# The SSD norm's squares, root and scaling behind the next gate's tanh, merge and product; its last transposes behind the first output projection

### Which function is being tuned?

```python
o = rmsnorm(o, gla_norm_g.reshape(GLA_HEADS, GLA_DV)).reshape(Bsz, L, GLA_V)
o = (o * jax.nn.silu(g.astype(f32))).astype(x.dtype)
...
y = y.reshape(Bsz, L, SSD_INNER) * jax.nn.silu(z.astype(f32))
y = rmsnorm(y.reshape(Bsz, L, SSD_GROUPS, SSD_INNER // SSD_GROUPS),
            ssd_norm_g.reshape(SSD_GROUPS, SSD_INNER // SSD_GROUPS)).reshape(Bsz, L, SSD_INNER).astype(x.dtype)

merged = jax.nn.sigmoid(gate_a) * (o @ w_br_gla) + jax.nn.sigmoid(gate_b) * (y @ w_br_ssd)
out = x + merged @ w_out
```

### Which lines change?

In stages 2 and 6, ScalarE's squares of `yx` and its copies to `hpad`, and GpSimd's mean and power, move to the next stage (3 and 7), behind that stage's tanh and merge. VectorE's product of stages 2 and 6 moves ahead of the SSD output's operations, and its scaling to `yg` in stages 3 and 7 moves behind that stage's product and convolution. The transposes of `yg` of a slice's second chunk, and the copy to `ygT`, move in the next dense phase from ahead of the input transposes to behind the first half of the output projection; the ring's order follows. The last pass without chunks keeps its products where they were.

```diff
--- before.py
+++ after.py
@@ -75,12 +75,12 @@
     for p in range(NSC + 2):
         if p < NSC:
             f += [("a", p), ("dt", p)]
-        if 1 <= p <= NSC:
-            t_.append(("yg", 2 * p - 1))
         if p == 1:
             f += [("s", "xcA"), ("s", "xcB")]
         if p + 1 < NSC:
             t_.append(("x", 2 * p + 2))
+        if 1 <= p <= NSC:
+            t_.append(("yg", 2 * p - 1))
         if p < NSC:
             f.append(("w2", p))
         if 2 <= p:
@@ -617,8 +617,6 @@
                     for ti in range(2):
                         i = proj_tok(bdt[:, ti, :], 2 * p + ti, C_DT, 8)
                     i.then_inc(*dtm.up(p))
-                if 1 <= p <= NSC:
-                    ssd_transpose(2 * p - 1)
                 if p == 1:
                     e.wait_ge(*p_act.at("xc"))
                     b = take("s", "xcA")
@@ -641,6 +639,8 @@
                     i.then_inc(*w2m.up(p))
                 if 2 <= p:
                     out_proj(p - 2, 0)
+                if 1 <= p <= NSC:
+                    ssd_transpose(2 * p - 1)
                 if p == NSC:
                     s_proj("gb0", C_GB, 512)
                     e.wait_ge(*p_dve.at("yT1"))
@@ -880,8 +880,6 @@
                 if p < NSC:
                     e.wait_ge(*amm_.at(p))
                     copy(alr[:, :], bank_of[("a", p)][0:16, 0:SC]).then_inc(*alrc.up(p))
-                if 1 <= p <= NSC:
-                    ssd_copy(2 * p - 1)
                 if 1 <= p and p + 1 < NSC:
                     norm_scale(2 * p + 3)
                 if p == 1:
@@ -923,6 +921,8 @@
                     if p == 1:
                         e.wait_ge(*p_act.at("ae"))
                         act(a_s, a_s, AF.Ln, bias=1.0).then_inc(*p_act.up("al"))
+                if 1 <= p <= NSC:
+                    ssd_copy(2 * p - 1)
                 if p < NSC:
                     e.wait_ge(*scan.at(p))
                     act(eb[:, :, :], bpos[:, :, :], AF.Exp, scale=-1.0 / 16).then_inc(*ebe.up(p))
@@ -1066,7 +1066,7 @@
                     if chunk and i % 4 == 1:
                         e.wait_ge(*sup.at(c, "mul"))
                         copy(S_bf[:, :, :], S_f[:, :, :]).then_inc(*scp.up(c))
-                    if chunk and i % 4 == 2:
+                    if chunk and i % 4 == 3:
                         e.wait_ge(*yzd.at(c))
                         if c:
                             e.wait_ge(*yrst.at(c - 1, "mean"))
@@ -1416,6 +1416,8 @@
                                 hs = slice(h * 128, (h + 1) * 128)
                                 ins = stt(og[:, hs], b[:, hs], sm[:, 8 + h:9 + h], gt[:, hs], ALU.mult, ALU.mult)
                             ins.then_inc(*ogd.up(c))
+                            if 1 <= p:
+                                gate_mul(p, i)
                             e.wait_ge(*ymm.at(c))
                             e.wait_ge(*xdd.at(c, 1))
                             tt(yx[:, :], bank_of[("y", c)][:, :], yx[:, :], ALU.add).then_inc(*yxd.up(c))
@@ -1429,19 +1431,19 @@
                             e.wait_ge(*hup.at(c, "mul"))
                             e.wait_ge(*hmm.at(c))
                             tt(hT_f[:, :, :], hT_f[:, :, :], bank_of[("h", c)][:, 0:256].rearrange("p (h q) -> p h q", h=4), ALU.add).then_inc(*hup.up(c, "add"))
-                        else:
-                            e.wait_ge(*yrst.at(c, "pow"))
-                            e.wait_ge(*yzd.at(c))
-                            if c:
-                                e.wait_ge(*ygt.at(c - 1))
-                            for g in range(2):
-                                gsl = slice(g * 256, (g + 1) * 256)
-                                ins = ts(yg[:, gsl], yx[:, gsl], sm[:, 12 + g:13 + g], None, ALU.mult)
-                            ins.then_inc(*ygd.up(c))
-                    if 1 <= p <= NSC:
+                    if 1 <= p <= NSC and (i % 4 != 2 or p == NSC):
                         gate_mul(p, i)
                     if i in (1, 3, 5) and p + 1 < NSC:
                         convolve(p + 1, i - 1)
+                    if p < NSC and i % 4 == 3:
+                        e.wait_ge(*yrst.at(c, "pow"))
+                        e.wait_ge(*yzd.at(c))
+                        if c:
+                            e.wait_ge(*ygt.at(c - 1))
+                        for g in range(2):
+                            gsl = slice(g * 256, (g + 1) * 256)
+                            ins = ts(yg[:, gsl], yx[:, gsl], sm[:, 12 + g:13 + g], None, ALU.mult)
+                        ins.then_inc(*ygd.up(c))
                     sample(p, i)
 
             for n, t in (("S_f", S_f), ("S_bf", S_bf), ("hT_f", hT_f), ("hpad", hpad), ("xbc", xbc_raw), ("qpad", qpad),
@@ -1574,17 +1576,17 @@
                         e.tensor_scalar(out=sm[:, 8:12], in0=ss[:, 8:12], scalar1=1.0 / 128, scalar2=EPS, op0=ALU.mult, op1=ALU.add).then_inc(*orst.up(c, "mean"))
                         e.wait_ge(*orst.at(c, "mean"))
                         e.tensor_tensor(out=sm[:, 8:12], in0=sm[:, 8:12], in1=negh[:, 0:1].broadcast_to([128, 4]), op=ALU.pow).then_inc(*orst.up(c, "pow"))
-                    if p < NSC and i % 4 == 2:
+                    if i == 7 and p + 2 < NSC:
+                        input_rstd(2 * p + 5)
+                    if 1 <= p <= NSC:
+                        merge(p, i)
+                    if p < NSC and i % 4 == 3:
                         e.wait_ge(*ysq.at(c))
                         if c:
                             e.wait_ge(*ygd.at(c - 1))
                         e.tensor_scalar(out=sm[:, 12:14], in0=ss[:, 12:14], scalar1=1.0 / 256, scalar2=EPS, op0=ALU.mult, op1=ALU.add).then_inc(*yrst.up(c, "mean"))
                         e.wait_ge(*yrst.at(c, "mean"))
                         e.tensor_tensor(out=sm[:, 12:14], in0=sm[:, 12:14], in1=negh[:, 0:1].broadcast_to([128, 2]), op=ALU.pow).then_inc(*yrst.up(c, "pow"))
-                    if i == 7 and p + 2 < NSC:
-                        input_rstd(2 * p + 5)
-                    if 1 <= p <= NSC:
-                        merge(p, i)
                     if i == 5 and p + 2 < NSC:
                         input_rstd(2 * p + 4)
                     if i == 6 and p + 1 < NSC:
```

### What does the profiler show before the change?

The page is one execution under the profiler, slowest core; times in us unless marked ns, Lnnn a source line. Parts: engine busy times, 40 slices in busy tenths (PEclk is TensorE's granted clock), DMA queues, the critical chain, the costliest instruction groups (busy, mean ns, idle before and its releaser), DMA issues.

```text
span 644.6 us, 14239 instructions; the slowest of 8 cores (638.8 to 644.6 us)
## 1 busy us (share of the span) xinstructions
PE 548.2 (85%) x4375; PEld 393.3 (61%) x4375; DVE 451.1 (70%) x997; ACT 348.1 (54%) x814; POOL 170.6 (26%) x268
## 2 busy tenths in 40 slices
PE   2629986998699878998799979997999988998994
PEld 1427545776377655677478757776577756673661
DVE  5157764779688987699569976898679957663333
ACT  4466667654746556555745673657565565342221
POOL 7012112532203231042203540335014221231322
PEclk9969995999699998999799989999899989998998
DMA  9999999401204002221213121411120201020401
GB/s 160 175 146 173 158 154 172 106 29 39 85 17 151 24 29 82 96 76 36 67 64 104 49 55 42 152 38 61 35 100 18 83 1 67 2 79 9 132 2 69
DMA packets 30506, 50.50 MB, mean 78 GB/s; under 512 B 5946, under 2 KB 17821, under 8 KB 30432
## 3 DMA queue, kind: packets, MB, share of 16 engines
q0 software_dynamic: 15664, 14.21, 17.4%
q1 hardware_dynamic: 14768, 35.38, 17.3%
HBM read 50.63 MB, written 13.26 MB: 99 GB/s over the span
## 4 chain that ended last, share of the span: by engine, by line
PE 52%; issue 13%; DVE 12%; ACT 10%; DMA 7%; POOL 3%; DVEq 1%; ACTq 0%; POOLq 0%; SPq 0%
PE pb L456 49%; DMA glas<-xn 4%; DMA w_in_bf<-w_in 3%; DVE caccs L1121 3%; DVE yx L1113 2%; DVE yx L1118 1%; DVE og L1121 1%; ACT sqj L797 1%; ACT L797 1%; DVE tg L1121 1%; PE pt L479 1%; POOL mrgT L1565 1%; ACT tg L797 1%; PE pt L610 1%; ACT decay L797 1%
## 5 line engine op out<-in xcount | busy, mean ns | idle before, releaser
L456 PE MATMUL pb<-xnT,w_in_bf 128*128 128x256 bf16 (+1 forms) x1728 | 211.1, 278 | 13.4 <-DMA w_in_bf<-w_in 8.1
L456 PEld LDWEIGHTS pb<-xnT,w_in_bf 128*128 128x128 bf16 (+1 forms) x1728 | 169.7, 99 | 47.7 <-issue 18.4
L456 PE MATMUL pb<-w_in_bf,xnT 128*128 128x512 bf16 (+1 forms) x512 | 96.8, 330 | 9.0 <-ACT tg L797 8.5
L1565 POOL TENSOR_TENSOR mrgT<-tg 128x256 bf16<-128x256 f32 x64 | 49.9, 780 | 137.5 <-DVE tg L1121 137.5
L1121 DVE SCALAR_TENSOR_TENSOR caccs<-xbc_raw,prm,caccs 128x256 f32<-128x256 f32 x144 | 67.9, 534 | 16.3 <-ACT caccs L797 16.1
L456 PE MATMUL pb<-wout,mrgT 128*128 128x512 bf16 x256 | 68.1, 427 | 1.9 <-POOL mrgT L1565 1.8
L456 PEld LDWEIGHTS pb<-w_in_bf,xnT 128*128 128x128 bf16 x512 | 40.3, 98 | 47.1 <-issue 13.4
L797 ACT ACTIVATE tg<-pb 128x512 f32<-128x512 f32 x64 | 38.1, 595 | 55.6 <-PE pb L456 43.3
L1121 DVE SCALAR_TENSOR_TENSOR tg<-tg,pb 128x512 f32<-128x512 f32 x64 | 43.7, 683 | 33.4 <-PE pb L456 27.4
L456 PEld LDWEIGHTS pb<-wout,mrgT 128*128 128x128 bf16 x256 | 26.8, 108 | 39.5 <-issue 18.7
L456 PE MATMUL pb<-ogT,wbrg 128*128 128x256 bf16 x256 | 38.4, 272 | 11.8 <-ACT tg L797 7.3
(11 more groups left out here) (226 smaller groups left out, 1001.7 us busy)
## 6 DMA issues: line engine op xcount, KB each, us to landing
xb<-xp SPq DMA_DIRECT2D x32, 512.0 KB, 5.0
w_in_bf<-w_in POOLq DMA_DIRECT2D x8, 1024.0 KB, 51.6
yp<-xb SPq DMA_DIRECT2D x16, 512.0 KB, 3.0
wout<-w_out POOLq DMA_DIRECT2D x2, 1024.0 KB, 66.1
w_in_bf<-w_in POOLq DMA_DIRECT2D x3, 512.0 KB, 26.8
ebn<-sgla SPq DMA_DIRECT2D x5, 256.0 KB
glas<-ebn SPq DMA_DIRECT2D x5, 256.0 KB
ebn<-sssm SPq DMA_DIRECT2D x5, 256.0 KB
```

Source lines behind the costliest of these rows:

```text
L456: return e.matmul(out, lhsT=lhsT, rhs=rhs, start=start, stop=stop)
L1565: e.tensor_tensor(out=mrgT[:, i, :], in0=tg[:, 0, :], in1=tg[:, 1, :], op=ALU.add).then_inc(*mrg.up(p - 1, i))
```

### What were the times without the change?

| | before |
|---|---|
| median of 3 runs | 644.27 us (643.25 to 645.4) |
| the profiled execution: its time, its span | 646.16 us, 644.6 us |
| spans of the 8 cores | 638.8 to 644.6 us |
| granted clock of the 8 cores, mean | 0.934 to 0.942 |
| PE busy | 548.2 us, 85% |
| DVE busy | 451.1 us, 70% |
| ACT busy | 348.1 us, 54% |
| POOL busy | 170.6 us, 26% |

### What was predicted before the run?

The prediction took TensorE as the engine to feed, its largest single wait being for gate tiles. Savings of 4 to 8 us over eight periods plus 1 to 2 us from the clock gave 637 us, 8 in 10 between 629 and 644.

### What happened to the run time?

Change in run time: +0.79%.

The changed kernel is slower: its runs over those of the kernel before give a ratio of 1.0079, 95% interval 1.0053 to 1.0104, so about 5 us. The medians are 651.57 us and 644.27 us (five runs each); two of the five runs of the changed kernel had one die at a lower clock than the other, and the ratio leaves these out.

A forecast was written before the change was run, and what follows sets the result against it.

The forecast's parts named there:

- The gates wait, and the product, merge and tanh come sooner: Stage 6 of a period: product about 1.2 us sooner, next tanh some 1.5 us, most of TensorE's 1.73 us wait gone.
- 0.5 to 1 us per period net: Whole loop: net saving in each of eight gated periods, so 4 to 8 us.
- about 54 us: Middle of the kernel: the length given to each of the loop's eight gated periods.
- The transposes only move, and their wait returns behind the projection: Dense phase: the SSD norm's transposes' 0.94 us wait leaves its start and returns behind the first output projection.
- 1 to 2 us from the clock: Whole kernel: added saving if TensorE idled too little to be slowed; up to 3.4 us in the stretch read.
- ScalarE waits for the transposes and VectorE for the late root, 0.5 us per period, 648 us: Strongest way to the other side: ScalarE's decay exponentials and VectorE held up, 0.5 us per period making about 648 us.
- The chance of 0.11 for slower: Whole kernel: chance given to a slower result, beside 0.72 for faster and 0.17 for within 0.3%.

### Why was the prediction wrong?

The main cause of the measured outcome: in the last stage of pass 7 (the last pass with a recurrence), VectorE's scaling of the SSD output had to wait 2.24 us for a root (the norm's power, on GpSimd) that now came late, and the sample's copies, which free the bank that TensorE's transposes need, stood behind it. The stretch from pass 7's last merge (GpSimd's sum of a gate eighth) to the first of pass 8 became 4.1 us longer, as the mean of the cores: 2.8 us until those transposes, and 1.3 us behind them, at a lower clock. With only the second chunk's scaling moved further back the mean core ended 5.1 us sooner, 4.9 us of it in that stretch, and the kernel took 644.80 us, ratio 0.9997 to the kernel before, where the changed kernel had 1.0079. Ahead of that, passes 3 to 6 had won 6.7 us and passes 1 and 2 had lost 5.1 us, so the mean core reached pass 7 only 1.3 us sooner than before.

- "The gates wait, and the product, merge and tanh come sooner": right, and shown. In the stage of pass 3 that was read, TensorE's wait fell from 1.73 to 0.47 us. With the change in passes 4 to 6 alone the kernel took 640.74 us, ratio 0.9928 (0.9908 to 0.9948).
- "0.5 to 1 us per period net" over eight periods: for passes 3 to 6 the size was low (1.5 to 2.1 us each, mean of the cores), and the step that failed is the multiplication by eight. One stage of pass 3 stood for all. Only seven passes have both gates and recurrences, the eighth keeps its order, and three of the seven lost: pass 1 2.4 us, pass 2 2.8 us and pass 7 3.8 us. What differs is what stands on VectorE behind the moved operations, in program order. By the kernel's text, passes 1 and 2 update a third piece of the sample's state in stage 6 and sum it up in stage 7. Pass 3 has no third piece, passes 4 to 6 update their pieces in stages 1, 3 and 5, and pass 7 ends with the sample's copies. The periods of "about 54 us" are a misreading that the sum does not use: the first merges of passes 1 to 7 lie 65.6 to 75.0 us apart.
- What happened in passes 1 and 2: ScalarE waits ahead of stage 6's tanh for the store of a piece, and that tanh comes late. VectorE's gate product, now first, idles at it (5.00 us in pass 2), and the SSD output, the next piece's update and its store, done until then while tanh was awaited, come behind it. ScalarE's exponentials in the dense phase wait for that store. With only the product put back behind the SSD output, pass 4 began 1.0 us later than before instead of 3.8 us; but passes 4 to 6 lost their win, and the kernel took 649.44 us. The dense phases behind passes 1 and 2 have two such waits, VectorE's for the root and ScalarE's for the store. With the scaling moved out of the way they still lost 3.2 and 3.1 us, with the product put back 2.2 and 2.7 us. With squares, root and scaling all back they lost 0.2 us each, so it is the late norm that costs there; but then the stages lost, and the kernel took 660.92 us. No run took away both waits and kept the stages' win, so how the loss divides between the two is not shown.
- "The transposes only move, and their wait returns behind the projection": right. With the transposes late and nothing else changed the kernel took 645.64 us, ratio 1.0006 (0.9992 to 1.0021). In the changed kernel they have to be late: put back early, TensorE waited 20.3 us in all for the scaled output and the kernel took 654.03 us.
- "1 to 2 us from the clock": not seen, and of the other sign. The dense phase that was read ran at 0.71 of full speed as before, and a core spent 82.4 us of its span at half clock instead of 78.1 us (mean of the cores).
- "ScalarE waits for the transposes and VectorE for the late root, 0.5 us per period, 648 us": this named the root's wait, and put it into the sum at nothing. It was no even cost: the dense phases lost 0.9 to 1.7 us behind passes 3 to 6, which the stages' 2.8 to 3.3 us cover, 3 us behind passes 1 and 2, and 4.1 us behind pass 7. That 648 us lies near the measured time is luck. The chance of 0.11 for slower was too low, since what stands behind the scaling in each pass's order was not read.

The Trainium skill, "PSUM — Partial Sum Buffer", section "Engine vs sequencer instructions", says that the queues of ScalarE, VectorE and GpSimd are strictly first in, first out. By that rule the trace agrees: the 0.47 us copies started at 586.11 us, right behind the scaling that had waited 2.24 us.

What stays open: why the cores lie further apart with the change in all passes. Over the runs that the ratios count, the gap from the first core to the last was 8.3 us on average in the changed kernel, 7.5 us with the scaling still later, 3.9 us with the change in passes 4 to 6 alone and 4.4 us before. So about half of the changed kernel's loss in time is this spread, and with the scaling still later the traced mean core was 2.7 us ahead of the kernel before, and the time, which is the slowest core's, the same. And the kernel with the change in passes 4 to 6 and only the harmless parts elsewhere was not tried.

### What carries over to other kernels?

Before an operation is moved on an engine, read what stands behind its old and its new place in that engine's order, in every pass that differs, and not only what it releases: an instruction that waits takes everything behind it along. A saving read from one iteration may be multiplied only by the iterations that carry the same work; first and last passes, and passes with side work, are read by themselves. If a reordering touches several engines, its parts need not be worth anything singly, so a part undone tells the cost of that combination and not of the part. And a change can be judged by segments between marks only if it does not move work across the marks.

### What did the runs show of the hardware?

TensorE's half clock made a wait dearer than its length. The four 128x128 f32 products of `hT_f` at the end of pass 7 took 1.06 us on all eight cores behind waits of 4.29 to 4.46 us, and 0.60 us on all eight where the wait had been 1.45 to 1.61 us. In the kernel before, behind waits of 2.92 to 3.09 us, they took 0.60 us on four cores and 0.86 to 1.06 us on the other four. From the transposes ahead of them to the first merge of pass 8 it was 17.8 us on the cores that stayed at full clock, and 19.1 to 20.5 us in the changed kernel, where the granted clock over the first 10 us was 0.71 to 0.86. Over 582 to 592 us (windows view, core 6) the granted clock was 0.83 in the changed kernel,

```profile
582.00:592.00 10.00, 5.54 (x32) 3.18 (x32) 4.00 (x10) 2.63 (x8) 1.62 (x3) 0.83 0.08 14
```

and 1.00 with the scaling still later,

```profile
582.00:592.00 10.00, 10.00 (x60) 4.84 (x58) 3.61 (x7) 2.97 (x6) 1.70 (x5) 1.00 0.09 14
```

that is, stretches at 1.2 GHz in the first and 2.4 GHz throughout in the second. The Trainium skill, "TensorE: Matmul & The Clock Gate", Part 1, says that the clock is set by how busy the engine has been; the trace agrees, with these two rows: in the first TensorE was busy for 5.54 of the 10 us and in the second for all of them.

A store of a 256 KB sample piece took long to release its buffer. It was issued at 224.34 us in the changed kernel (timeline, core 6),

```profile
224.34 0.55 SPq L1681 DMA_DIRECT2D glas<-xn  x1
```

and ScalarE, which waited for it alone at the end, went on at 237.92 us, 13.6 us later. In the kernel before it was 13.2 us (220.79 to 233.98 us). Another such store, `glas<-ebn` at 244.88 us, released its buffer 7.9 us later, at 252.78 us. In pass 3's dense phase this was a second limit right behind VectorE: with VectorE's own wait taken out, ScalarE's wait for the store grew from 1.22 to 3.78 us.
